# Own-token weights as plain float32 in two column tiles, token-major gates, and a 19-slot weight ring

**Profiler page.** How to read it: one execution, slowest core, us unless ns; L and a number is a source line. 1 busy time by engine, 2 the same in 40 slices (tenths; PEclk the granted TensorE clock), 3 DMA queues, 4 the chain that set the end, 5 groups by cost and what they waited for, 6 DMA issues and landing times.

```text
span 652.0 us, 8509 instructions; the slowest of 8 cores (644.3 to 652.0 us)
## 1 busy us (share of the span) xinstructions
PE 585.1 (90%) x3007; PEld 465.5 (71%) x3007; DVE 360.1 (55%) x501; ACT 225.4 (35%) x290; POOL 149.9 (23%) x138
## 2 busy tenths in 40 slices
PE   0357999999999999998999999899999999789975
PEld 0135788888887787886888889799779868566621
DVE  2998545565566557566112124796788778711200
ACT  3433331312331133213121215556566677511100
POOL 2456201011111111110000005297582243100000
PEclk9998999999999999998999999998999999889999
DMA  8991565766676666765555541004911499899995
GB/s 224 340 309 65 180 208 174 245 193 210 213 258 238 186 251 208 258 207 196 205 206 205 180 161 66 0 2 161 351 69 66 155 311 338 299 319 343 340 338 220
DMA packets 23514, 138.54 MB, mean 212 GB/s; under 512 B 2736, under 2 KB 2992, under 8 KB 10416
## 3 DMA queue, kind: packets, MB, share of 16 engines
q1 hardware_dynamic: 15408, 108.63, 49.1%
q0 software_dynamic: 8064, 29.36, 13.6%
HBM read 137.72 MB, written 0.26 MB: 212 GB/s over the span
## 4 chain that ended last, share of the span: by engine, by line
PE 41%; DMA 26%; DVE 14%; issue 11%; ACT 5%; SPq 2%; POOLq 1%; DVEq 0%; POOL 0%; ACTq 0%
DMA ada_ring<-ada_rest 19%; PE ps L1155 7%; PE ps L1157 7%; PE ps L1156 7%; DMA ring<-stream 5%; PE ps L1494 4%; DVE slab L784 3%; DVE ada_ring L784 3%; DMA slab<-ada_head 2%; PE ps L1327 2%; PE ps L1328 2%; PE ps L1266 2%; PE ps L1267 2%; PE ps L1268 2%; ACT w_hi L527 2%
## 5 line engine op out<-in xcount | busy, mean ns | idle before, releaser
L1155 PE MATMUL ps<-n_hi,w_hi 128*128 128x512 f32 x368 | 147.0, 399 | 23.7 <-POOL n_lo L435 22.8
L1156 PE MATMUL ps<-n_lo,w_hi 128*128 128x512 f32 x368 | 145.3, 395 | 0.0
L1157 PE MATMUL ps<-n_hi,w_lo 128*128 128x512 f32 x352 | 139.2, 396 | 0.0
L811 DVE TENSOR_TENSOR w_lo<-raw,w_hi 128x2048 fp32r<-128x2048 f32 x30 | 68.7, 2290 | 88.4 <-ACT w_hi L527 88.4
L784 DVE SCALAR_TENSOR_TENSOR ada_ring<-ada_ring,sc 128x1024 f32<-128x1024 f32 x56 | 67.6, 1222 | 69.2 <-DMA ada_ring<-ada_rest 69.0
L1155 PEld LDWEIGHTS ps<-n_hi,w_hi 128*128 128x128 f32 x368 | 70.2, 191 | 45.7 <-issue 31.5
L527 ACT ACTIVATE w_hi<-raw 128x2048 fp32r<-128x2048 f32 x32 | 61.1, 1910 | 79.1 <-PE ps L1157 78.9
L1156 PEld LDWEIGHTS ps<-n_lo,w_hi 128*128 128x128 f32 x368 | 70.2, 191 | 14.5 <-issue 0.2
L1157 PEld LDWEIGHTS ps<-n_hi,w_lo 128*128 128x128 f32 x352 | 67.2, 191 | 14.3
L1155 PE MATMUL ps<-mid,w_hi 128*128 128x512 f32 (+1 forms) x208 | 75.0, 361 | 2.1 <-DVE w_lo L811 2.1
L457 POOL DMA_DIRECT2D ada_ring<-ada_rest x56 | 29.8, 532 | 200.3 <-DVE ada_ring L784 200.3
(11 more groups left out here) (270 smaller groups left out, 852.7 us busy)
## 6 DMA issues: line engine op xcount, KB each, us to landing
ring<-stream SPq DMA_DIRECT2D x59, 1024.0 KB, 13.7
ada_ring<-ada_rest POOLq DMA_DIRECT2D x56, 512.0 KB, 5.8
raw<-up SPq DMA_DIRECT2D x22, 1024.0 KB, 6.1
raw<-down SPq DMA_DIRECT2D x11, 1024.0 KB, 6.0
slab<-ada_head SPq DMA_DIRECT2D x8, 1024.0 KB, 27.8
h<-xT SPq DMA_DIRECT2D x2, 1024.0 KB, 9.7
ring<-xw SPq DMA_DIRECT2D x1, 800.0 KB, 8.1
sc<-c_rows SPq DMA_DIRECT2D x1, 512.0 KB, 13.1
```

Source lines behind the costliest of these rows:

```text
L811: v.tensor_tensor(w_lo[u % 2][:], raw[u % 2][:], w_hi[u % 2][:].bitcast(F32), ALU.subtract).then_inc(lo_done, 1)
L1155: pe.matmul(dst, whi, xhi, start=first, stop=False, skip_group_check=True)
L1156: pe.matmul(dst, whi, xlo, start=False, stop=False, skip_group_check=True)
L1157: return pe.matmul(dst, wlo, xhi, start=False, stop=last, skip_group_check=True)
```

**Starting point.**

| | us |
|---|---|
| median of 3 runs | 655.34 (654.02 to 655.61) |
| the profiled execution's own time | 653.51 |
| its span on the slowest core | 652.0 |
| PE busy | 585.1 (90%) |
| DVE busy | 360.1 (55%) |
| ACT busy | 225.4 (35%) |
| POOL busy | 149.9 (23%) |
| DMA moved | 138.54 MB, mean 212 GB/s |

**Task.**

```python
h = h + 0.5 * gt1 * swiglu(n1, w1_ffn1, w3_ffn1, w2_ffn1)          # 1024 -> 2816 -> 1024
n = modulate(rmsnorm(h, g_mix), sh2, sc2)
q_sb, k_sb, v_sb, q_d, k_d, v_d, q_i, k_i, w_i = split(n @ w_in)    # 512 x6, 64 x3, 8
y_sb = stick_breaking_attention(q_sb, k_sb, v_sb)                   # 8 heads of 64
y_d = dsa_attention(rmsnorm(q_d), rmsnorm(k_d), v_d, q_i, k_i, w_i) # top 128 keys
gates = sigmoid(n @ w_gate + b_gate)                                # 1024 -> 2 x 1024
g_sb, g_d = split(gates, 2)
mixed = (g_sb * (y_sb @ w_proj_sb) + g_d * (y_d @ w_proj_dsa)) @ w_out
h = h + gt2 * mixed
h = h + 0.5 * gt3 * swiglu(n3, w1_ffn2, w3_ffn2, w2_ffn2)
```

**Change tried.** All weights that serve the own tokens alone (queries, gates, the two projections, the output projection) are used as the second block's are: raw float32 in the ring, no split, two column tiles of 64 tokens by 256 columns. Only the first small unit, keys and values are still split (14 halves in place of 54), their low parts all on GpSimd. `fold` with its four matmuls is gone; results that must be feature-major (queries, the merged gates' product, the output projection) are turned by two transposes each. The gates and the gated mixing stay token-major, so the gates' bias comes as a broadcast array from memory. The 8 columns of `w_i` move into the products for all tokens. The ring has 10 slots from the start, and slots are added in place as memory becomes free, up to 19. The number of streamed units and the order of use stay.

```diff
 RING = 9
-MORE = 4
-MORE_AT = V_G + 13
-LATE = 4
-LATE_AT = V_U + 8
-ORDER = list(range(RING))
+FIRST_SLOTS = RING + 1
+ADDED_SLOTS = {V_K + 1: [10, 11], V_V1: [12, 13], V_G + 3: [14, 15, 16], V_G + 5: [17, 18]}
+FREED_WITH = {k: v for v, slots in ADDED_SLOTS.items() for k in slots}
+SLOTS = FIRST_SLOTS + len(FREED_WITH)
+ORDER = list(range(FIRST_SLOTS))
...
-    ORDER.append(k)
+    ORDER += [k] + ADDED_SLOTS.get(v, [])
...
+SPLITS = [0, 1, 2, 3] + list(range(2 * V_K, 2 * V_V1 + 2))
...
+                elif v == RING:
+                    sp_q.wait_ge(down_tiles, 2 * KD)
                 elif BEFORE[v] is not None:
                     sp_q.wait_ge(w_used, 2 * BEFORE[v] + 2)
...
+                    sp_q.wait_ge(w_used, 2 * FREED_WITH[slot] + 2)
+                    if FREED_WITH[slot] == V_G + 3:
+                        sp_q.wait_ge(ysb_mm, 1)
+                    elif FREED_WITH[slot] == V_G + 5:
+                        sp_q.wait_ge(yd_mm, 1)
...
+                if BEFORE[v] == V_V1:
+                    sp_q.dma_start(gates[:], gate_bias).then_inc(bias_in, 16)
...
-            def group(g, x, ready=None, between=None):
-
-                first, n, bank = GROUPS[g]
+            def own_half(hu, k0, last, dst, x, ready=None):
+
+                pe.wait_ge(*arrived(hu))
+                for r in range(2):
+                    k = k0 + r
+                    if ready is not None:
+                        pe.wait_ge(*ready(k))
+                    w = raw_half(hu)[:, r * S:(r + 1) * S]
+                    ins = own_pair(dst, x[:, k, :], (w[:, 0:256], w[:, 256:512]), k == 0, k == last)
+                ins.then_inc(w_used, 1)
+
+            def group(v0, n, bank, c0, x, ready=None, between=None):
+
                 for i in range(n):
-                    hu = first + i
                     if between is not None and i in between:
                         between[i]()
-                    pe.wait_ge(*lo_ready(hu))
-                    for r in range(2):
-                        k = 2 * i + r
-                        if ready is not None:
-                            pe.wait_ge(*ready(k))
-                        w = split(hu, slice(r * S, (r + 1) * S))
-                        pe.matmul(ps[:, bank, :], x[:, k, :], w[0], start=k == 0, stop=False, skip_group_check=True)
-                        ins = pe.matmul(ps[:, bank, :], x[:, k, :], w[1], start=False, stop=k == 2 * n - 1,
-                                        skip_group_check=True)
-                    ins.then_inc(w_used, 1)
-
-            def fold(g, bank, c0=0):
-
-                pe.wait_ge(*staged(g))
-                for t in range(4):
-                    ins = pe.matmul(ps[:, bank, c0 + t * OWN:c0 + (t + 1) * OWN], stage[:, g % 2, t * P:(t + 1) * P],
-                                    folds[:, 0:OWN], start=t == 0 and c0 == 0, stop=t == 3, skip_group_check=True)
-                ins.then_inc(fold_done, 1)
-
-            group(G_QI, n_own)
+                    own_half(2 * v0 + i, 2 * i, 2 * n - 1, ps[:, bank, c0:c0 + 256], x, ready)
+
+            def turn(src, bank, c0, done):
+
+                for t in range(2):
+                    ins = pe.transpose(ps[:, bank, c0 + t * P:c0 + (t + 1) * P], src[:, t * P:(t + 1) * P], ident[:])
+                ins.then_inc(done, 1)
+
+            pe.wait_ge(own_n_done, 1)
+            group(V_QI, 4, 0, 0, n_own)
...
+            group(V_G + 6, 4, 3, 256, n_own)
+            pe.wait_ge(ysb_done, 2)
+            group(V_PS, 2, 5, 0, ysb_own)
+            group(V_PS + 1, 2, 6, 0, ysb_own)
+            pe.wait_ge(yd_done, 2)
+            group(V_PD, 2, 1, 0, yd_own)
+            group(V_PD + 1, 2, 2, 0, yd_own)
...
+            turn_merged(0)
+            group(V_O, 4, 4, 0, mg_own, lambda k: (mg_done, k // 4 + 1), {2: lambda: turn_merged(1)})
+            group(V_O + 2, 4, 7, 0, mg_own, None, {3: lambda: turn_out(0)})
+            turn_out(1)
```

More of the change, by code:

```diff
@@ L59 @@
 RING = 9
-MORE = 4
-MORE_AT = V_G + 13
-LATE = 4
-LATE_AT = V_U + 8
-ORDER = list(range(RING))
+FIRST_SLOTS = RING + 1
[3 more added lines that the diff above has]
+ORDER = list(range(FIRST_SLOTS))
 SLOT_OF, BEFORE = [], []
 for v in range(V_END):
[L67 to L72, removed]
+    k = ORDER.pop(0)
     BEFORE.append(max((u for u in range(v) if SLOT_OF[u] == k), default=None))
     SLOT_OF.append(k)
-    ORDER.append(k)
[L78 to L87, removed]
+    ORDER += [k] + ADDED_SLOTS.get(v, [])
+SPLITS = [0, 1, 2, 3] + list(range(2 * V_K, 2 * V_V1 + 2))
+C_BADA, C_G, C_GQ, C_GK, C_FIRST, C_END = 0, 72, 96, 97, 98, 99
 ADA_TILES = 7 * KD
@@ L103, in half_tokens, with layer_kernel @@
     return slice(th * HALF, (th + 1) * HALF)
[L106 to L115, removed]
+def layer_kernel(nc, columns, xT, c_rows, ada_head, ada_rest, up1, down1, xw, gate_bias, stream, out):
     ctx = ExitStack()
@@ L186, in layer_kernel @@
         ring_at = [mid_at + i * 4 * SLOT for i in range(RING)]
-        ring_at += [raw_at, raw_at + 4 * SLOT, mid_at + RING * 4 * SLOT, mid_at + (RING + 1) * 4 * SLOT]
-        ring_at += [raw_at + (2 + i) * 4 * SLOT for i in range(LATE)]
+        ring_at += [raw_at + i * 4 * SLOT for i in (4, 5, 2, 3)] + [n_lo_at + 4 * SLOT]
+        ring_at += [raw_at, raw_at + 4 * SLOT, mid_at + RING * 4 * SLOT, mid_at + (RING + 1) * 4 * SLOT, n_hi_at]
         ring = [sb(f"ring{i}", [P, SLOT], at=at) for i, at in enumerate(ring_at)]
@@ L265, in layer_kernel @@
         nx1, n1_hi, n1_lo = sem("nx1"), sem("n1_hi"), sem("n1_lo")
[L266 to L272, removed]
+        own_n_done, own_h_done = sem("own_n_done"), sem("own_h_done")
+        ring_in = [sem(f"ring_in{i}") for i in range(SLOTS)]
+        hu_hi, hu_lo, w_used = sem("hu_hi"), sem("hu_lo"), sem("w_used")
+        staged, q_turned, bias_in = sem("staged"), sem("q_turned"), sem("bias_in")
+        x_tile, wi_done = sem("x_tile"), sem("wi_done")
         ki_tok, ki_t, ki_hi_done, ki_lo_done = sem("ki_tok"), sem("ki_t"), sem("ki_hi_done"), sem("ki_lo_done")
@@ L297, in layer_kernel @@
         down_own, y_scaled, h3, out_in = sem("down_own"), sem("y_scaled"), sem("h3"), sem("out_in")
[L300 to L303, removed]
         def lo_ready(hu):
-            return (hu_lo_pool if lo_by_pool(hu) else hu_lo_dve), lo_count[hu]
+            return hu_lo, SPLITS.index(hu) + 1
         def arrived(hu):
@@ L497, in _ @@
             g.memset(qsb[:], 0.0).then_inc(masks, 1)
-            for hu in range(4, SPLIT_END):
-                if lo_by_pool(hu):
-                    lo(hu)
+            for hu in SPLITS[4:]:
+                lo(hu)
         @block.scalar
@@ L568, in hi, with his @@
                     act.wait_ge(ada_sum, ADA_TILES)
-                elif hu < 8:
+                elif hu // 2 == V_V1:
+                    act.wait_ge(w_used, 2 * V_V0 + 2)
+                else:
                     act.wait_ge(*used(UNITS1 - 1))
-                else:
-                    act.wait_ge(w_used, hu - 7)
                 a.activation(hi_half(hu), raw_half(hu), ACT.Copy).then_inc(hu_hi, 1)
[L575 to L578, removed]
+            def his(v):
+                hi(2 * v)
+                hi(2 * v + 1)
             def square1(th, o):
@@ L627, in _, with to_stage @@
             for y in range(2):
-                act.wait_ge(x_tile, y + 1)
-                both = ps[:, 1 + y, 0:2 * XC].rearrange("p (b n) -> p b n", n=XC)
+                act.wait_ge(*((x_tile, 1) if y == 0 else (w_used, 2)))
+                both = ps[:, 1 + y, 0:2 * XW].rearrange("p (b n) -> p b n", n=XW)
                 a.activation(ksq[:, 2 * y:2 * y + 2, :], both[:, :, 0:HD], ACT.Square)
                 a.activation(vd[:, 2 * y:2 * y + 2, :], both[:, :, HD:2 * HD], ACT.Copy).then_inc(vd_done, 1)
-            values(0, 0)
-            act.wait_ge(w_used, 2)
-            a.activation(wis[:], ps[:, 7, 0:NH], ACT.Copy).then_inc(wi_copy, 1)
+                if y == 0:
+                    values(0, 0)
             act.wait_ge(k_norm, 1)
             a.activation(kr[:], kr[:], ACT.Sqrt, bias=eps[:], scale=1.0 / HD).then_inc(k_std, 1)
-            his(8, 2)
+            his(V_K + 1)
             values(1, 0)
-            his(10, 2)
-            def to_stage(g):
-                first, n, bank = GROUPS[g]
[L643 to L649, removed]
+            def to_stage(n, v_end, bank, c0):
+                act.wait_ge(w_used, 2 * v_end)
+                a.activation(stage[:, n % 2, :], ps[:, bank, c0:c0 + 256], ACT.Copy).then_inc(staged, 1)
             act.wait_ge(ki_t, 1)
             a.activation(ki_hi[:], ps[:, 4, :], ACT.Copy).then_inc(ki_hi_done, 1)
-            his(14, 2)
-            to_stage(G_QS)
-            act.wait_ge(fold_done, G_QI + 1)
+            to_stage(0, V_QS, 0, 0)
+            to_stage(1, V_QD, 7, 0)
+            act.wait_ge(q_turned, 1)
             for n, (own, _) in enumerate(HALVES):
@@ L693, in _ @@
             keys(3)
-            his(26, 2)
             for c in range(2):
@@ L740, in _ @@
```

(175 more changed lines are left out.)

210 lines of the change are left out of this document (78 added, 132 removed).

**Effect.** Faster: a run takes 3.2% less time than it did.

| | before | changed |
|---|---|---|
| median, us | 655.17 (654.02 to 655.61, 4 runs) | 634.29 (630.98 to 636.69, 4 runs) |
| ratio | | 0.968 (95% interval 0.9633 to 0.9727) |
| span of the profiled execution, slowest core | 652.0 | 632.0 |
| PE, DVE, ACT, POOL busy | 585.1, 360.1, 225.4, 149.9 | 566.8, 315.9, 177.1, 106.7 |

The change makes the kernel 20.9 us faster. The forecast was 28 us.

The account below looks back on a forecast made before the run. The prediction took the weight stream (span 619 us) and TensorE (span 622 us, a little later) as close limits; with 2 us for their interplay the span is 624 us and the time 627 us, range 618 to 639.

Parts of the forecast that it names:

- 19 slots: Weight stream's ring: units 19 to 21 load from 480 us, unit 22 from about 494 us, then without a gap.
- both limits end close together: Kernel end: stream span 619 us, TensorE span 622 us, TensorE's a little later.
- TensorE's path: Second block from 556 us: 11 rounds of 3.87 us and 22 down steps of about 0.9 us give 618 us.
- The forecast's risk: Low parts on GpSimd delay keys some 20 us, eight-core DMA rate drops: 660 us; chance of slower 0.02.
- the stream's sum: Weight stream from unit 22 at about 494 us: 38 units times 3.1 us give 612 us, a span of 619 us.
- the interplay: Kernel end, stream and TensorE limits together: costs perhaps 2 us, for a span of 624 us.

**Why the prediction was right, and what it mis-sized.**

**The main cause.** The end of this kernel is set by the stream of 1 MB weight units, and the change lets that stream run in full earlier: from about 502 us instead of 520 us. The last unit landed at 625.85 us instead of 645.28 us, and the time fell by 20.9 us (655.17 to 634.29 us). Both parts of the change contribute. The changed computation with the old ring rule (9 slots, 4 more from unit 24 on and 4 more from unit 35 on, of 59) took 641.9 us where the kernel before took 652.5 us, 10.6 us less (slowest of cores 0 to 3 of one chip, as are the next numbers); TensorE then waited 16.2 us for units behind 500 us, against 7.7 us before. The same computation with 10 slots at the start and 4 more by the end of keys and values took 628.4 us, another 13.5 us less, and these waits fell to 5.3 us.

**The slots that pay are the early ones.** They are those that the queue can fill while TensorE is at keys, values and attention, which release little. With the last five of the 19 left out, the kernel lay 24.1 us below the kernel before on the same cores; with all 19 it lay 23.7 us below it, on another chip. The forecast credited 19 slots; 14 do.

**That both limits end close together was roughly right.** It was forecast that TensorE's path would end at 622 us and the stream at 619 us. With half of each down unit left out of the transfers (all 19 slots kept) the kernel took 622.3 us and TensorE never waited for the stream: this is TensorE's own limit, as forecast. It is 6.1 us less than the kernel with 14 slots. With extra matmuls, 10.65 us long, put ahead of the up part of the second block the kernel took only 3.2 us more than that one, and the waits for the stream, 5.3 us there, were gone. But the order was the wrong way round and the distance larger: the forecast had TensorE last by 3 us, in the profile it is the stream, by the 8.0 us that TensorE waits for it.

**TensorE's path was sized well.** The up part was forecast to start at 556 instead of 572.6 us and started at 553.35 us. Column tiles did take 3.60 us for 8 steps, as in the second block before. The 96 fold matmuls and the waits for low parts are gone. The forecast's risk, low parts on GpSimd that delay the keys, didn't come: TensorE shows no wait for them. The trace has 10 weight halves split on GpSimd, 2.4 us each at the median for keys and values (the description of the change counts 14). The last key unit had been used by 483.9 us against 491.1 us before, by the issue that waits for it; the forecast had 480 against 489.

**The step that missed: the stream's sum.** Forecast: unit 22 of 0 to 59 at 494 us, then 38 units at 3.1 us, last landing at 612 us. It came at 625.85 us, 13.9 us later, in two terms.

First, unit 22 takes the slot of the last value unit, and that is used only behind the keys, the first attention products and the last values: it was issued at 500.30 us, 6.3 us late. Of these, 3.9 us are the keys' later end (483.9 in place of 480 us), and 2.4 us lie behind it: the forecast left 14 us from there to the release of the last value unit, and it took 16.4 us, as the kernel before had shown (491.10 to 507.48 us). Until then the engines stood at a busy share of 0.04 for 5 us; a pause there was part of the forecast.

Secondly, from that issue to the last landing it took 125.6 us in place of 118. The gates' bias, 0.5 MB that the forecast left out, is 1.6 us of that at 3.1 us for 1 MB. The other 6 us are the price of a unit. From 505 to 625 us the core moved 331 GB/s where the sum had 340, some 3 us; and from 500 to 505 us, where the transfers start, it moved 151 GB/s, some 2.5 us. With both in it a unit cost 3.26 us (38.5 units in 125.6 us, 322 GB/s). The trace before had that price: 40 units from the issue at 514.91 us to the landing at 645.28 us are 3.26 us each.

The forecast of 627 us came within 7 us although its stream was 13 us short (a span of 619 us, measured 632.0 us). That is in part chance: it took TensorE's end, 622 us, as the later one and added 2 us for the interplay.

The Trainium skill (HBM Reference, Specifications (TRN2)) says that two cores share one memory stack and that each gets about 358 GB/s when both stream. The traces agree in kind, with a lower number: with all cores streaming, stretches of 10 us show 317 to 349 GB/s, and the whole stretch above 322 GB/s, a tenth below that figure; here the measured number counts. They also show the sharing. In a kernel with 36 small extra matmuls ahead of the gates, core 0 moved 416 GB/s from 505 to 510 us while core 1 moved 2 GB/s, and core 1 moved 423 GB/s from 515 to 520 us while core 0 moved 31 GB/s.

**Where the time of the stream is lost or kept.** 36 small extra matmuls cost 4.3 us ahead of the first gate unit (631.2 to 635.5 us) and some 3 us ahead of the up part (3.2 us against the kernel with 14 slots). Ahead of the gates they tore a gap of 6.8 us into the stream (shares 0.53 and 0.12 in two stretches of 5 us) and moved the last landing from 622.94 to 628.13 us. Ahead of the up part they tore none (the shares stayed at 0.97 to 1.03 from 505 to 600 us), and the stream ended no later; they cost only what TensorE's path had beyond its waits. So a delay of TensorE counted for the stream only where the queue was out of free slots.

What stays open: how much of the 10.6 us of the quicker computation is owed to the removed splits and how much to the removed folds; no run took them apart. The early slots under the old computation weren't run either, so what they give alone is not shown. And 14 against 19 slots was measured on two chips, so 2 us between them aren't resolved.

**What to carry to other kernels.**

When a stream of weights ends the kernel, find the first moment from which its queue never idles again, count the units behind it, and multiply by what a unit costs from such an issue to the last landing, taken with all cores streaming (3.26 us in both kernels here, where a single full stretch suggested 3.1); that moment, not the depth of the ring, is what a change has to move. Read it from the release of the slot that the next unit takes, not from an earlier point of the program. And before crediting a stream-side gain, work out the other limit as well: here TensorE's path would have stopped it some 6 to 10 us further on.

**What the runs showed of the hardware.**

Small matmuls do not come at the same price everywhere. 36 of them (plain float32, 128 columns each) took 8.04 us ahead of the gates, where TensorE had been busy without a break and the granted clock was 1.00. They took 10.65 us behind the wait for the norm, where it was 0.77. In the changed kernel, without them, the granted clock was 0.50 in the 3 us of that wait, with TensorE busy for 0.66 us, and 0.70 in the first up round, which took 5.16 us in place of 3.60. With the 36 ahead of it that round took 3.60 us.

```profile
550.20:553.30 3.10, 0.66 (x2) 0.50 (x2) 1.74 (x5) 1.60 (x2) 0.00 (x0) 0.50 0.99 344
553.35:558.50 5.15, 5.15 (x36) 3.46 (x38) 0.19 (x1) 0.00 (x0) 0.00 (x0) 0.70 0.98 344
```

The first row is the wait at the norm and the second the first up round, both of the changed kernel. A granted clock of 0.50 is the lower of the two levels, 1.2 GHz in place of 2.4. The Trainium skill (TensorE: Matmul & The Clock Gate, What's actually happening) names the same two speeds; the row agrees.

A busy share of the DMA engines near 1.00 is not one rate. Core 1 of the kernel with extra matmuls ahead of the gates:

```profile
505.00:510.00 5.00, 5.00 (x47) 4.14 (x47) 0.66 (x3) 0.00 (x0) 0.00 (x0) 1.00 0.00 2
515.00:520.00 5.00, 4.49 (x41) 4.29 (x40) 0.92 (x2) 0.76 (x2) 0.00 (x0) 1.00 1.01 423
```

Core 0 had shares of 1.01 and 0.12 in these two stretches, at 416 and 31 GB/s. So the engines of either core were full at some 420 GB/s while the other core moved almost nothing, and full at 317 to 349 GB/s with all cores streaming.
